# The rotation's swap moved from TensorE to a VectorE shuffle, its products to GpSimd

## The diff under test

The swap of the two halves of 16 channels is a stream shuffle on VectorE, from the copied tile into the temporary, with lane i taking lane i^16 of each 32. The signs go into the table of the sines. GpSimd multiplies the temporary by the sines, the copy by the cosines, and adds. The 32 matmuls by the swap matrix in the first two layers, and the functions that placed them, are gone; one semaphore counts the 16 rotations of a layer instead of two.

```diff
-        "grid_rope": np.stack([np.cos(ang), np.sin(ang)], 1).astype(f),
+        "grid_rope": np.stack([np.cos(ang), np.where((d % 32 < 16)[:, None], -np.sin(ang), np.sin(ang))], 1).astype(f),
...
+    HALVES_SWAPPED = [i ^ 16 for i in range(32)]
...
-            product_t(T, pe, L + "q", w_in, COL_Q, 8, KT, own, n, before=turn_q, fill=lambda j: mod_pe(T, pe, L + "proj", 12 + j))
+            product_t(T, pe, L + "q", w_in, COL_Q, 8, KT, own, n, fill=lambda j: mod_pe(T, pe, L + "proj", 12 + j))
...
-            product_t(T, pe, L + "k", w_in, COL_K, 8, KT, both((HH, HL), 2 * SEQ), 2 * SEQ, before=turn_k,
-                      fill=lambda j: mod_pe(T, pe, L + "proj", 20 + j))
-            product(T, pe, L + "v", w_in[:, COL_V:COL_P], KT, D, [0, 1, 2, 3], lefts((HH, HL)), before=turn_last,
-                    fill=behind_values)
+            product_t(T, pe, L + "k", w_in, COL_K, 8, KT, both((HH, HL), 2 * SEQ), 2 * SEQ, fill=lambda j: mod_pe(T, pe, L + "proj", 20 + j))
+            product(T, pe, L + "v", w_in[:, COL_V:COL_P], KT, D, [0, 1, 2, 3], lefts((HH, HL)), fill=behind_values)
...
             for i, (nm, j) in enumerate(ROPES):
-                key = (L + nm + "_rot", j)
                 x = (QT if nm == "q" else KTT)[:, j, 0:SEQ]
-                wait_result(pool, key)
+                pool.wait_ge(S(L + "swapped"), i + 1)
+                pool.tensor_tensor(rope_tmp[:, i % 4, :], rope_tmp[:, i % 4, :], grid[:, 1, :], ALU.mult).then_inc(pool_step, 1)
                 pool.tensor_tensor(x, x, grid[:, 0, :], ALU.mult).then_inc(pool_step, 1)
-                count["pool"] += 1
+                count["pool"] += 2
                 pool.wait_ge(pool_step, count["pool"])
-                wait_read(pool, key)
-                pool.tensor_tensor(x, x, rope_tmp[:, i % 4, :], ALU.add).then_inc(S(L + nm + "_roped"), 1)
+                pool.tensor_tensor(x, x, rope_tmp[:, i % 4, :], ALU.add).then_inc(S(L + "roped"), 1)
...
-            def rope_sin(nm, j):
-
-                key = (L + nm + "_rot", j)
+            def rope_swap(nm, j):
+
                 i = ROPES.index((nm, j))
-                wait_result(dve, key)
+                wait_read(dve, (L + nm, j))
                 if i >= 4:
-                    nm2, j2 = ROPES[i - 4]
-                    dve.wait_ge(S(L + nm2 + "_roped"), j2 + 1)
-                read_out(dve.tensor_tensor(rope_tmp[:, i % 4, :], bank(key)[:, 0:SEQ], grid[:, 1, :], ALU.mult), key)
+                    dve.wait_ge(S(L + "roped"), i - 3)
+                x = (QT if nm == "q" else KTT)[:, j, 0:SEQ]
+                dve.stream_shuffle(rope_tmp[:, i % 4, :], x, HALVES_SWAPPED).then_inc(S(L + "swapped"), 1)
...
             for i, rope in enumerate(ROPES):
-                rope_sin(*rope)
+                rope_swap(*rope)
                 mod_dve(dve, L + "proj", 12 + i)
                 for _ in range(2 if l and i >= 6 else 1):
                     conv_step()
```

More of the change, by code:

```diff
@@ L1345, in _ @@
             us = units_of[l]
-            pe.wait_ge(S(L + "q_roped"), 8)
-            pe.wait_ge(S(L + "k_roped"), 8)
+            pe.wait_ge(S(L + "roped"), len(ROPES))
             for j in range(4, 8):
@@ L1826, in _ @@
                 lambda_sums()
-            dve.wait_ge(S("grid_loaded"), 16 * (l + 1))
             for i, rope in enumerate(ROPES):
-                rope_sin(*rope)
+                rope_swap(*rope)
                 mod_dve(dve, L + "proj", 12 + i)
```

## The program it belongs to

```python
def _rotate(x, cos, sin):
    n = x.shape[-1] // 2                       # 16
    x1, x2 = x[..., :n], x[..., n:]
    return jnp.concatenate([x1 * cos - x2 * sin, x2 * cos + x1 * sin], axis=-1)

def apply_axial_rope(x, rope):                 # x: ..., 64; half = 32
    cos_r, sin_r, cos_c, sin_c = rope
    return jnp.concatenate([_rotate(x[..., :half], cos_r, sin_r),
                            _rotate(x[..., half:], cos_c, sin_c)], axis=-1)

    q, k, v = diff_qkv(h, w_q, w_k, w_v)
    q = apply_axial_rope(q, rope)
    k = apply_axial_rope(k, rope)
```

## Where the time went without the edit

| | us |
|---|---|
| median of three runs (2211.35 to 2217.54) | 2213.51 |
| span of the profiled execution | 2206.9 |
| TensorE matmuls, busy | 2128.5 (96%) |
| VectorE, busy | 1442.9 (65%) |
| GpSimd, busy | 178.1 (8%) |
| layer 0: rotations, first to last matmul start of q; first of k | 128.9 to 173.6; 180.0 |
| layer 0, 118 to 175: TensorE / VectorE / GpSimd busy of 57 | 57.0 / 48.6 / 14.3 |
| layer 1, 1056 to 1084: TensorE / VectorE / GpSimd busy of 28 | 28.0 / 28.0 / 12.1 |
| layer 1, 1084 to 1131: TensorE / VectorE / GpSimd busy of 47 | 47.0 / 43.9 / 12.8 |
| GpSimd, product by cosines of q / of k, mean of one | 0.902 / 0.869 |
| GpSimd, sum of q / of k, mean of one | 0.952 / 0.980 |

### Profiler output for the unedited kernel

One profiled execution on the slowest core, in us unless ns is written; L12 is line 12 of the kernel. 1 busy time (PEld: TensorE's weight loads), 2 busy tenths in 40 slices (PEclk: granted clock), 3 DMA queues, 4 the chain that ended last, 5 costly groups with the idle time before them and its releaser, 6 DMA issues. The chain is left out here.

```text
span 2206.9 us, 32856 instructions
## 1 busy us (share of the span) xinstructions
PE 2128.5 (96%) x13074; PEld 1835.4 (83%) x13074; DVE 1442.9 (65%) x2148; ACT 891.7 (40%) x1396; POOL 178.1 (8%) x251
## 2 busy tenths in 40 slices
PE   5999999999999999999999999999999999999998
PEld 3777767888888887788886998998888998898997
DVE  3487585664567766237967676875696775566764
ACT  3222374432342222235326555444455444444443
POOL 3422000010010000004310001000100000000000
PEclk9999999999999999999999999999999999999999
DMA  8544301333326666234420564776633666543663
GB/s 286 162 142 128 112 6 58 89 93 105 123 86 182 187 207 221 92 115 131 132 86 21 162 190 151 238 222 204 179 115 89 190 194 199 153 133 111 194 202 124
DMA packets 428653, 320.81 MB, mean 145 GB/s; under 512 B 25925, under 2 KB 379702, under 8 KB 428502
## 3 DMA queue, kind: packets, MB, share of 16 engines
q1 hardware_dynamic: 425408, 310.52, 46.6%
q0 software_dynamic: 2656, 8.03, 1.3%
q10 hardware_dynamic: 438, 0.17, 0.0%
HBM read 317.62 MB, written 1.05 MB: 144 GB/s over the span
## 5 line engine op out<-in xcount | busy, mean ns | idle before, releaser
L344 DVE TENSOR_TENSOR split<-raw,split 128x1024 fp32r<-128x1024 f32 (+1 forms) x382 | 459.6, 1208 | 368.1 <-ACT split L341 367.1
L355 PE MATMUL PS<-HH,split 128*128 128x256 f32 (+1 forms) x1752 | 585.0, 334 | 4.0 <-DVE HL L2212 1.7
L357 PE MATMUL PS<-HH,split 128*128 128x256 f32 (+1 forms) x1752 | 573.7, 327 | 0.0
L356 PE MATMUL PS<-HL,split 128*128 128x256 f32 (+1 forms) x1752 | 573.5, 327 | 0.0
L341 ACT ACTIVATE split<-raw 128x1024 fp32r<-128x1024 f32 (+1 forms) x382 | 389.5, 1034 | 363.0 <-PE PS L357 325.6
L355 PEld LDWEIGHTS PS<-HH,split 128*128 128x128 f32 x1752 | 329.1, 188 | 42.5 <-issue 10.2
L356 PEld LDWEIGHTS PS<-HL,split 128*128 128x128 f32 x1752 | 329.3, 188 | 31.2 <-issue 1.0
L357 PEld LDWEIGHTS PS<-HH,split 128*128 128x128 f32 x1752 | 329.0, 188 | 31.3
L355 PE MATMUL PS<-HH,apart 128*128 128x256 f32 x800 | 228.7, 286 | 16.9 <-DVE HL L495 11.7
L356 PE MATMUL PS<-HL,apart 128*128 128x256 f32 x800 | 224.8, 281 | 0.0
L357 PE MATMUL PS<-HH,apart 128*128 128x256 f32 x800 | 224.6, 281 | 0.0
(11 more groups left out here) (340 smaller groups left out, 3076.6 us busy)
## 6 DMA issues: line engine op xcount, KB each, us to landing
raw<-in_w_in_dram SPq DMA_DIRECT2D x120, 512.0 KB, 4.2
raw<-in_w_ffn_in_dram SPq DMA_DIRECT2D x88, 512.0 KB, 4.8
raw<-in_l_w_gate_up_dram SPq DMA_DIRECT2D x88, 512.0 KB, 3.9
G<-in_w_mod_dram SPq DMA_DIRECT2D x82, 512.0 KB, 4.0
raw<-in_w_ffn_out_dram SPq DMA_DIRECT2D x44, 512.0 KB, 3.5
raw<-in_l_w_down_dram SPq DMA_DIRECT2D x44, 512.0 KB, 4.6
raw<-in_l_w_in_dram SPq DMA_DIRECT2D x28, 512.0 KB, 3.9
raw<-in_w_attn_out_dram SPq DMA_DIRECT2D x16, 512.0 KB, 4.0
```

The costliest lines, as they stand in the source:

```text
L344: eng.tensor_tensor(c["low"], c["raw"], c["high"].bitcast(F32), ALU.subtract).then_inc(low_done, 1)
L355: pe.matmul(out, a[0], b[0], start=first, stop=False)
L356: pe.matmul(out, a[0], b[1], start=False, stop=False)
L357: return pe.matmul(out, a[1], b[0], start=False, stop=last)
```

## Forecast, written ahead of the run

TensorE was taken to set the time in both rotation stretches, with late VectorE splits stalling it. Layer 0 at -3.5 us plus layer 1 at +7 us gave +3.5 us, 2217 us, range 2206 to 2226.

## On the chip

The edit hardly moved the run time (+0.47%).

The changed kernel took 2225.16 us, median of nine runs (2218.25 to 2232.9), beside 2214.93 us of the kernel before (nine runs, 2211.32 to 2218.39): a ratio of 1.0047, 95% interval 1.003 to 1.0064. Timed again later on one chip it took 2226.53 us beside 2215.78 us, a ratio of 1.0054 (1.0033 to 1.0074). It is slower, by 0.5%.

What follows compares the result with a forecast made beforehand.

Steps and rivals of the forecast that it cites:

- The removed matmuls are worth 0.44 us each, 14 us in all.: Both rotation stretches: dropping 32 instructions of rotation matmuls, 0.44 us each, saves 14 us if TensorE stays the limit.
- The splits of the weights come two turns later, because they are counted from the thing that VectorE waits for.: VectorE's order: low halves of weights, counted from the wait's key, now the tile itself, come two turns later.
- GpSimd's third operation slows VectorE by about 0.5 us per rotation.: Rotation turns: a third GpSimd operation per tile, some 0.9 us, makes VectorE's four conv taps about 0.5 us longer.
- The shuffle costs VectorE what the product cost.: VectorE in each rotation: a shuffle of 256 elements takes about the 0.41 us of the product it replaces.
- Layer 0: sixth q chunk near 150 us, 7 saved, 3.5 lost in waiting.: Layer 0: split moves from 139.5 to near 150 us, TensorE wants it near 146; saves 7, stalls 3.5.
- Layer 1: TensorE waits some 7 us for the first k chunk, the k tiles go at VectorE's pace of about 6 us, the values start 6 to 8 us late.: Layer 1, without slack: 7 us wait, k tiles about 6 us instead of 5.5, values 6 to 8 us late, removed matmuls included.
- The sum, +3.5 us.: Whole kernel: layer 0's -3.5 us and layer 1's +7 us make +3.5 us, about 2217 us.

## Review

### Why the prediction was right in direction and stages, and short in size

It forecast 2217 us, 3.5 us slower, with a range of 2206 to 2226; measured were 2225.16 us and 10.2 us slower. That is 0.8 us inside the range, and timed again the kernel took 2226.53 us, outside it: that the range held is in part luck. Slower by more than 0.3%, which came, had a chance of 0.33; within 0.3% had 0.47. The main cause of the time lost in the two rotation stretches is that the weight splits come later in VectorE's order: with them alone put back, the kernel took 2206.17 us. About half of the loss of the whole kernel goes with a lower granted clock, which the prediction had no term for. A layer's stage is the time from ScalarE's copy of its first q tile to its last copy of the values.

- *The removed matmuls are worth 0.44 us each, 14 us in all.* Right where TensorE stays the limit. With the weight splits in their old places and the third GpSimd operation left out, the two stages were 12.6 us shorter than before (7.2 and 5.4); in layer 0, 16 matmuls at 0.44 us make 7.0, and in layer 1 TensorE still waited 2 us.
- *The splits of the weights come two turns later, because they are counted from the thing that VectorE waits for.* Right, and this is the main cause. With the splits alone put back to their old places, the changed kernel took 2206.17 us, a ratio of 0.9972 (0.9951 to 0.9993) to the one before, instead of 1.0047; the stages fell by 3.4 us in layer 0 and 7.1 in layer 1, and the wait of TensorE for a split in layer 0 (3.1 us) was gone. The late places alone, put into the kernel before, made that one 0.57% slower; part of that is a wait of 0.79 us per rotation between VectorE and TensorE that the shuffle does not have.
- *GpSimd's third operation slows VectorE by about 0.5 us per rotation.* Right: four taps of the convolution beside a rotation took 3.11 us instead of 2.62, and 2.61 with the operation left out. Without it layer 1 was 6.2 us shorter, layer 0 1.7: the second cause. A page of the Trainium skill, SBUF — State Buffer, section "SBUF: two separate sides", says that a GpSimd operation that reads SBUF and a VectorE operation with two SBUF inputs share a port pair under an exclusive lock, and that the loser blocks fully. The direction agrees; the size here is smaller, three operations of 2.6 us together lengthen 1.67 us of taps by 1.44, and the measured size decides.
- *The shuffle costs VectorE what the product cost.* Right: 0.44 us against 0.41.
- *Layer 0: sixth q chunk near 150 us, 7 saved, 3.5 lost in waiting.* It was split at 150.14, TensorE waited 3.1 us, and the stage was 3.8 us shorter. *Layer 1: TensorE waits some 7 us for the first k chunk, the k tiles go at VectorE's pace of about 6 us, the values start 6 to 8 us late.* The first k tile was copied 7.3 us later than before, counted from the first q tile, the k tiles were 6.07 us apart, and the stage was 7.8 us longer. But most of the waiting lay earlier, 6.1 us before three q chunks and 1.6 before the first k chunk. Nor do the terms as written make 6 to 8: 7 us of waiting and 0.5 more for each of eight k tiles, less the 7 saved, are 4. They fit if the 7 us are taken as the delay against before.
- *The sum, +3.5 us.* Here it failed, by a term that it didn't have. The two stages gave +4.0 us (+6.4 in a second profile), near the sum. The kernel lost 10 to 11 us, and the rest goes with TensorE's granted clock: 0.983 to 0.990 in 17 runs of the changed kernel, 0.987 to 0.994 in 42 of the one before. A straight line through the times of 76 runs of all kernels (those made before the changed kernel was timed again) against their mean clock, with one slope and an offset for each kernel, puts the changed kernel 5.2 us over the one before at the same clock, and 0.001 of clock at 1.7 us; the difference in mean clock, 0.0031, makes 5.3 us more. By the same line the changed kernel with the splits put back stands 6.0 us under the one before, without the third operation 2.4 under, with both 10.1 under, and the kernel before with late splits 10.8 over; their stages gave -6.5, -3.9, -12.6 and +10.2. At equal clock the times follow the stages within 3 us. No run set the clock, so this shows that time and clock go together, not more.
- *What stays open.* Part of the lower clock belongs to the waits: right after the 3.1 us wait in layer 1 the clock was at half for some 3 us. After a wait as long in layer 0 it was at half in one of the changed kernel's two profiles and at full in the other. The larger part is a stretch of 13.7 us at half clock in the third layer, which the change doesn't touch. It was in both profiles of the changed kernel and in those of the two kernels without the product by the sines, and in none of the other three. Such a stretch alone takes 0.0031 off the mean clock of 2223 us (half of 13.7 us), as much as the two kernels differ. Just before it TensorE had the same two waits, of about 0.55 and 1.15 us, as in the kernel before, whose clock stayed at full. With the splits back in place the mean clock was that of the kernel before (0.9902 against 0.9903), but it was also 0.9902 in the kernel before with late splits, where TensorE waited 6 us in these stages, and 0.9879 in the one whose waits were down to 2. So it doesn't follow the waits. A mean clock of 0.989 or less came in 15 of the 17 runs of the changed kernel and in 18 of the 42 of the one before: the low clock was more frequent with the change, but the kernel before has it too. Whether those runs of it hold the same stretch, and whether and by what the change makes it likelier, is not shown.

### What to carry to other kernels

When a wait is moved to another event, look for everything that is placed by that wait: here a helper put the weight splits into VectorE's queue at each wait, and an earlier event meant splits two turns later. Taking work off the busiest engine pays only while the engines that feed it keep ahead; before handing them more, measure how late their last feed may come (about 0.5 us in layer 1 here), and count what a neighbour's operation costs them besides its own time (0.5 us of VectorE for one GpSimd operation of 0.9). The edit that pays here is the shuffle together with splits kept two turns ahead: 0.28% faster than before (interval 0.07 to 0.49), with two lines more.

### What the runs showed of the hardware that was not expected

The time of one and the same kernel went with the granted clock by almost as much as the change cost: the kernel before, 13 runs on one chip, took 2208.08 to 2213.5 us in the six runs with a mean granted clock of 0.990 or more and 2215.78 to 2220.53 us in the seven with 0.989 or less. A stretch of 13.7 us at half clock put the changed kernel's profile back by 6 us. The same activity of TensorE was followed by half clock in one profile and not in another: a wait of 3.1 us in layer 0 of the changed kernel (0.50 for 3.4 us, or 1.00 throughout), and waits of 0.55 and 1.15 us in the third layer (0.50 for 13.7 us, or 1.00).
